# A two-layer trunk on one core: the mixer's convolution, sum banks and norm order re-worked, and the opening re-ordered

## The chip, the cores and the metric

The kernel runs on one core of one Trainium2 chip. A core has TensorE (PE: matrix products, with a separate stream of weight loads), VectorE (DVE), ScalarE (ACT), GpSimd (POOL) and SyncE (SP, which here only starts transfers), each with its own instruction stream, tied together by semaphores. Products are summed in eight banks (`bank[0]` to `bank[7]`, 128 partitions by 512 float32 each). The metric is the device time of one execution in microseconds; the runs of the kernel before took 983.63 us in the median of three (981.81 to 985.16).

## The reference, cut to what matters

`x` is 256 tokens of 1024 float32 values. Two layers, each a mixer and a feed-forward part, then a last norm:

```
h = RMSNorm(x); z = h @ W_in        # columns [x_lru | y_gate | c_q | c_kv | k_rope]
xc = causal_depthwise_conv4(x_lru) + b
r, i = sigmoid(xc @ Wa + ba), sigmoid(xc @ Wx + bx)      # 8 blocks of 64 channels
a = exp(-8 * r * softplus(-lambda)); u = sqrt(1 - a*a) * i * xc
h_t = a_t * h_(t-1) + u_t;  A = h * gelu(y_gate)          # 512 channels
q = RMSNorm(c_q) @ W_uq;  [k|v] = RMSNorm(c_kv) @ W_ukv;  rope on 32 of 96 dims
B = causal softmax attention over 8 heads
x = x + concat(A, B) @ W_out
x = x + FFN(RMSNorm(x))   # layer 0: dense SwiGLU, 2816 wide; layer 1: top-2 of 8 experts, 1792 wide
```

## The kernel before, in words

Every weight is used as a pair of float32r numbers, `w_hi` and `w_lo`, and so is every activation; `three` (L1273) makes a product of three matmuls (L1277 to L1279) into one bank. Weights come in chunks of at most 1 MB: SP loads chunk c into one of seven slots of `raw` as soon as the chunk seven before it is split (`lo_made`), ACT copies it to `w_hi` (`hi`, L664), DVE subtracts to `w_lo` (`lo`, L908), and both have three slots, which PE frees (`used`). The order of the work is written out by hand, for each engine in its own block, and an engine never passes an instruction that waits.

The opening: SP starts `x`, the first chunk of W_in, nine small transfers of parameter rows into `rows`, the positions, and the next chunks. PE first turns the parameter rows (L1368), DVE copies them to `params` (L928), and only then does DVE norm `x` (L914); after it DVE works out the rotary angles (L948 to L966), then splits the first chunk, then the input.

A norm (`rms` on POOL L586, `squares` on ACT, `norm` and `norm_split` on DVE) goes by the two blocks b of 128 tokens: ACT sums the squares, POOL makes 1/sqrt (L590, L591), DVE scales into `xn` (L914), PE turns `xn` (`norm_turn`, L1357), ACT and DVE write `act_hi` (L680) and `act_lo` (L921) from the banks. The sums to which `x` is added stand in banks 0 to 3 (block b in banks 2b and 2b+1).

The mixer of a layer has twelve chunks: 0 and 1 for the latents, 2 and 3 for x_lru, 4 W_uq, 5 W_ukv, 6 and 7 for y_gate, 8 to 11 W_out. ACT copies x_lru to `xl` (L723), and POOL makes the convolution: sixteen multiplications into four tiles (L614, L616), then three additions (L618 to L620), which set `conv_done`. PE runs the heads as a loop over i = 0 to 10 in which the steps of several heads overlap: `qk_turn(i)`, `scores(i-1)`, `p_turn(i-2)` (L1481), `values(i-3)` (L1488 to L1490), and at i = 2 to 5 one `gate_product` each (L1451), whose sums all go to bank 5. In step i = 2 PE waits for `conv_done` ahead of `p_turn(0)`. A gate product waits until ACT has read the one before (`gates_read`). DVE copies the turned queries and keys (L1032) and masks the scores (L1040); ACT makes exponentials (L788), gates (L749), the copies of the probabilities (L797), and the chunk copies 9 and 10 in steps 2 and 6. In step i = 8 the products with W_out begin; those of block 0 are complete first (`first_block_summed`), then those of block 1 (`used`). The experts at the end run as a loop over jobs of 21 chunks.

## Time and profile before

| what | value |
|---|---|
| runs | 983.63 us median (981.81, 983.63, 985.16) |
| profiled execution | 987.18 us, its span 985.4 us |
| PE busy | 903.9 us (92% of the span), granted clock 0.962 |
| DVE, ACT, POOL busy | 714.3 us (72%), 593.9 us (60%), 99.3 us (10%) |
| HBM read | 235.75 MB, 240 GB/s over the span |
| chain that ended last | PE 84%, POOL 6%, DVE 4%, ACT 4%, issue 1% |

The profile is one execution; its span is the time from its first to its last instruction, and 1.8 us lie around it. The span falls into an opening and first mixer (0 to 123 us), the dense feed-forward part (to 321 us), the second mixer (to 439 us), and routing and experts (to the end). "Busy" counts an instruction from its start to its end; matmuls are pipelined, so that a busy PE may still be at half of its clock. The granted clock is 1.00 at 2.4 GHz and 0.50 at 1.2 GHz.

### The profile page before, as it was taken

Reading aid. Unit: us, or ns where it says so; the run is one execution under the profiler, and the core shown is the slowest. Engines: PE = TensorE matmul, PEld = TensorE weight load, DVE = VectorE, ACT = ScalarE, POOL = GpSimd, SP = SyncE. Lnnn points to the kernel's source line nnn. Section 1 sums busy time; section 2 is a strip of 40 time slices with the busy share of each in tenths; the row PEclk is TensorE's granted clock in tenths of the full one; section 3 lists DMA queues with packets and bytes.
Section 4 is the critical chain, followed back from the end, with each engine's and each line's share of the span. In section 5 each row is a group of like instructions: output and inputs, shape, how many; then the busy total and the mean of one; then the engine's idle time right before and its main releaser. Section 6 shows DMA issues by size and latency. Waiting matters only on the chain.

```text
span 985.4 us, 14084 instructions
## 1 busy us (share of the span) xinstructions
PE 903.9 (92%) x4961; PEld 778.0 (79%) x4961; DVE 714.3 (72%) x851; ACT 593.9 (60%) x686; POOL 99.3 (10%) x118
## 2 busy tenths in 40 slices
PE   4966979999999896776999999999999999999995
PEld 4965779999998795664888888888888888888884
DVE  4644555445445464366899999999999999999985
ACT  6536443433443445535677777787777767777773
POOL 1483000000000176210000000000000000000000
PEclk9989989999999798895999999999999999999998
DMA  9503635565553441232699999999999999999971
GB/s 319 202 1 121 231 128 173 179 206 172 191 178 103 165 164 52 85 117 71 207 360 353 353 352 340 355 346 343 353 344 349 355 337 352 341 350 356 345 247 43
DMA packets 174210, 237.35 MB, mean 241 GB/s; under 512 B 9830, under 2 KB 149196, under 8 KB 174172
## 3 DMA queue, kind: packets, MB, share of 16 engines
q1 hardware_dynamic: 173996, 236.27, 70.6%
q0 software_dynamic: 176, 0.56, 0.2%
q8 instruction: 25, 0.41, 0.2%
q14 instruction: 13, 0.11, 0.0%
HBM read 235.75 MB, written 1.05 MB: 240 GB/s over the span
## 4 chain that ended last, share of the span: by engine, by line
PE 84%; POOL 6%; DVE 4%; ACT 4%; issue 1%; SPq 0%; DMA 0%; POOLq 0%; ACTq 0%; DVEq 0%
PE bank L1277 25%; PE bank L1279 25%; PE bank L1278 25%; PE bank L1605 2%; PE bank L1340 1%; PE bank L1451 1%; POOL ta L616 1%; POOL ts L616 1%; DVE w_lo L908 1%; POOL xc L620 1%; ACT pr L788 1%; POOL gg L616 1%; ACT w_hi L664 1%; PE bank L1616 1%; PE bank L1617 1%
## 5 line engine op out<-in xcount | busy, mean ns | idle before, releaser
L908 DVE TENSOR_TENSOR w_lo<-raw,w_hi 128x2048 fp32r<-128x2048 f32 (+2 forms) x225 | 511.6, 2280 | 145.2 <-ACT w_hi L664 144.8
L664 ACT ACTIVATE w_hi<-raw 128x2048 fp32r<-128x2048 f32 (+2 forms) x225 | 426.7, 1901 | 155.9 <-PE bank L1279 153.2
L1277 PE MATMUL bank<-w_hi,act_lo 128*128 128x512 f32 (+1 forms) x544 | 215.7, 397 | 12.3 <-DVE act_lo L1058 7.5
L1279 PE MATMUL bank<-w_hi,act_hi 128*128 128x512 f32 (+1 forms) x544 | 213.7, 393 | 0.0
L1278 PE MATMUL bank<-w_lo,act_hi 128*128 128x512 f32 (+1 forms) x544 | 213.6, 393 | 0.0
L1277 PE MATMUL bank<-act_hi,w_lo 128*128 128x256 f32 x480 | 136.6, 285 | 0.7 <-DVE act_lo L921 0.7
L1277 PE MATMUL bank<-w_hi,sm_lo 128*128 128x512 f32 (+1 forms) x336 | 135.8, 404 | 0.7 <-DVE w_lo L908 0.7
L1278 PE MATMUL bank<-act_lo,w_hi 128*128 128x256 f32 x480 | 135.8, 283 | 0.0
L1279 PE MATMUL bank<-act_hi,w_hi 128*128 128x256 f32 x480 | 135.8, 283 | 0.0
L1277 PEld LDWEIGHTS bank<-w_hi,act_lo 128*128 128x128 f32 x544 | 104.2, 192 | 35.9 <-issue 11.9
L1279 PE MATMUL bank<-w_hi,sm_hi 128*128 128x512 f32 (+1 forms) x336 | 130.8, 389 | 0.0
L1278 PE MATMUL bank<-w_lo,sm_hi 128*128 128x512 f32 (+1 forms) x336 | 130.0, 387 | 0.0
L1279 PEld LDWEIGHTS bank<-w_hi,act_hi 128*128 128x128 f32 x544 | 104.2, 191 | 20.7
L1278 PEld LDWEIGHTS bank<-w_lo,act_hi 128*128 128x128 f32 x544 | 104.3, 192 | 19.8
L1277 PEld LDWEIGHTS bank<-act_hi,w_lo 128*128 128x128 f32 x480 | 92.0, 192 | 2.0 <-issue 1.0
L1278 PEld LDWEIGHTS bank<-act_lo,w_hi 128*128 128x128 f32 x480 | 92.0, 192 | 0.5
L1279 PEld LDWEIGHTS bank<-act_hi,w_hi 128*128 128x128 f32 x480 | 92.0, 192 | 0.0
L590 POOL TENSOR_SCALAR mean<-ssq 128x1 f32<-128x1 f32 x10 | 3.2, 325 | 775.7 <-ACT xn L670 775.7
L1277 PEld LDWEIGHTS bank<-w_hi,sm_lo 128*128 128x128 f32 x336 | 63.6, 189 | 13.5 <-issue 2.1
L1279 PEld LDWEIGHTS bank<-w_hi,sm_hi 128*128 128x128 f32 x336 | 63.0, 188 | 13.8
L1278 PEld LDWEIGHTS bank<-w_lo,sm_hi 128*128 128x128 f32 x336 | 63.4, 189 | 10.8
L484 ACT ACTIVATE sm_hi<-bank 128x256 fp32r<-128x256 f32 x56 | 21.6, 386 | 52.9 <-PE bank L1340 52.9
(220 smaller groups left out, 802.0 us busy)
## 6 DMA issues: line engine op xcount, KB each, us to landing
raw<-in_expert_w_gate SPq DMA_DIRECT2D x112, 512.0 KB, 5.3
raw<-in_expert_w_up SPq DMA_DIRECT2D x112, 512.0 KB, 6.6
raw<-in_expert_w_down SPq DMA_DIRECT2D x112, 512.0 KB, 5.5
raw<-in_dense_w_gate SPq DMA_DIRECT2D x22, 512.0 KB, 3.8
raw<-in_dense_w_up SPq DMA_DIRECT2D x22, 512.0 KB, 4.8
raw<-in_dense_w_down SPq DMA_DIRECT2D x22, 512.0 KB, 4.3
raw<-in_w_in SPq DMA_DIRECT2D x16, 512.0 KB, 6.2
raw<-in_w_out SPq DMA_DIRECT2D x16, 512.0 KB, 5.3
```

The costliest lines, as they stand in the source:

```text
L484: act.activation(sm_hi[:, s % SLOTS, 0, :], bank[6 + s % 2][:, 0:FW], ACT.Copy).then_inc(hidden_hi_made, 1)
L616: ins = pool.tensor_scalar(tap[:, t, :], src, params[:, w:w + 1], None, ALU.mult)
L620: pool.tensor_tensor(xc[:], xc[:], gg[:], ALU.add).then_inc(conv_done, 1)
L664: act.activation(w_hi[:, split_slot(first, c), 0:width], raw[:, raw_slot(first, c), 0:width], ACT.Copy).then_inc(hi_made, 1)
L788: ins = act.activation(pr[:, h % 2, c0:c1], pr[:, h % 2, c0:c1], ACT.Exp, scale=-1.0, bias=nmx[:, h % 2, j:j + 1], accum_out=rs[:, j, h:h ...
L908: dve.tensor_tensor(w_lo[:, s, 0:width], raw[:, raw_slot(first, c), 0:width], w_hi[:, s, 0:width].bitcast(F32), ALU.subtract).then_inc(lo_ ...
L1277: pe.matmul(o, a_l, b_h, start=start, stop=False, **k)
L1278: pe.matmul(o, a_h, b_l, start=False, stop=False, **k)
L1279: return pe.matmul(o, a_h, b_h, start=False, stop=stop, **k)
L1340: ins = pe.transpose(bank[6 + s % 2][:, j * P:(j + 1) * P], h[:, j, :], ident[:])
L1451: ins = pe.matmul(bank[5][:, (t % 2) * SEQ:(t % 2 + 1) * SEQ], gate_bd[:, w, t, :], xc[:, t, :], start=True, stop=True)
L1605: ins = pe.matmul(bank[kt // 4][:, (kt % 4) * P:(kt % 4 + 1) * P], xg[k][:, b, f], s[:, b, :], start=(k == 0 and b == 0 and kt % 4 == 0), ...
```

## The change: what it does

Five things are changed, and each stands in the diff below.

1. **Opening.** The rows 0 to 4 of the parameters are started from ACT's queue, the last four from SP's. The first chunk is loaded, copied and split in two halves with semaphores of their own. DVE norms `x` ahead of copying the parameters, PE turns the parameter rows between the two blocks of `x`; the second chunk's copy and split come between the second and third step of the input's split; angles, softplus and the sine come after chunk 2.
2. **Convolution.** It goes from POOL to DVE, as four multiplications with the bias (`conv(3)`) and three times four multiply-adds into `xc` (`conv(2)`, `conv(1)`, `conv(0)`). PE waits for `conv_done` after `p_turn(0)` and just ahead of the first gate product.
3. **Gate products** of the second half of the channels go to bank 7, those of the first half stay in bank 5, and a gate product waits for the read of the one two before it. ACT's copy of chunk 10 goes from step 6 to step 8; DVE's splits of chunks 8, 9 and 10 go one place later each.
4. **Banks.** In layer 1 all mixer banks are exchanged (0 to 3 with 4 to 7); the dense part sums in banks 4 to 7 and multiplies in 0 to 3; the turned input of each norm goes to the banks that hold no sums then.
5. **Norms between the parts.** Block 0 is added, squared and normed ahead of block 1's addition, and the split of the next chunk 1 comes after block 1's addition (ACT: its copy between the two squares).

```diff
-            load_mix(0, 0, 1)
-            r0 = 0
...
+            _, k, src = next(iter(mix_sources(0)))
+            dst = raw[:, 0, 0:k * ZT].rearrange("p (k n) -> p k n", k=k)
+            sp.dma_start(dst[:, 0:2, :], src[:, 0:2, :]).then_inc(first_half_in, 16)
+            for k in (2, 3):
+                sp.dma_start(dst[:, k:k + 1, :], src[:, k:k + 1, :]).then_inc(landed[0], 16)
+            load_rows(sp, 5, 9)
...
-                pool.wait_ge(conv_input_copied, l + 1)
-                for j, tap in enumerate((ta, gg, ts, xc)):
...
-                pool.tensor_tensor(xc[:], xc[:], gg[:], ALU.add).then_inc(conv_done, 1)
...
             step = stepper(act, a_ch)
+            load_rows(act, 0, 5)
...
+                    act.wait_ge(first_half_in, 16)
+                    act.activation(w_hi[:, 0, 0:2 * ZT], raw[:, 0, 0:2 * ZT], ACT.Copy).then_inc(first_half_hi_made, 1)
+                    act.wait_ge(landed[0], 32)
+                    act.activation(w_hi[:, 0, 2 * ZT:4 * ZT], raw[:, 0, 2 * ZT:4 * ZT], ACT.Copy).then_inc(hi_made, 1)
                     act.wait_ge(params_ready, 1)
-                norm_split(2 * l, l * KT)
+                norm_split(2 * l, l * KT, None if l else lambda: hi(first, 1, 4 * ZT))
+                hi(first, 2)
...
-                    if i == 6:
-                        hi(first, 10)
                     if i == 7:
                         decay(1)
+                    if i == N_HEADS:
+                        hi(first, 10)
...
-                hi(f0, 0)
-                hi(f0, 1)
-                norm(2 * l + 1, lambda b: (mixer_added, NB * l + b + 1))
+                for b in range(NB):
+                    hi(f0, b)
+                    act.wait_ge(mixer_added, NB * l + b + 1)
+                    square(b)
...
+                def conv(j):
+
+                    for t in range(LT):
+                        w = 32 + (l * CONV_W + j) * LT + t
+                        src = xl[:, t, j:j + SEQ]
+                        if j == CONV_W - 1:
+                            cb = 64 + l * LT + t
+                            ins = dve.tensor_scalar(xc[:, t, :], src, params[:, w:w + 1], params[:, cb:cb + 1], ALU.mult, ALU.add)
+                        else:
+                            ins = dve.scalar_tensor_tensor(out=xc[:, t, :], in0=src, scalar=params[:, w:w + 1], in1=xc[:, t, :],
+                                                           op0=ALU.mult, op1=ALU.add)
...
+                dve.wait_ge(conv_input_copied, l + 1)
+                conv(3)
                 lo(first, 6)
...
-                    if i == 2:
+                    if i == 0:
+                        conv(2)
+                        conv(1)
+                    if i == 1:
+                        conv(0)
+                    if i == 3:
                         lo(first, 8)
-                    if i == 4:
+                    if i == 5:
                         lo(first, 9)
...
                 lo(f0, 0)
+                dve.wait_ge(first_block_summed, 2 * l + 1)
+                add_sums(bk, 0, mixer_added)
+                norm(2 * l + 1, 0)
+                dve.wait_ge(used, first + MIX_CHUNKS)
+                add_sums(bk, 1, mixer_added)
                 lo(f0, 1)
...
+                norm(2 * l + 1, 1)
...
                 def gate_product(w, k):
 
-                    if w or k:
-                        pe.wait_ge(gates_read, 4 * l + 2 * w + k)
+                    if w:
+                        pe.wait_ge(gates_read, 4 * l + k + 1)
...
-                        ins = pe.matmul(bank[5][:, (t % 2) * SEQ:(t % 2 + 1) * SEQ], gate_bd[:, w, t, :],
+                        ins = pe.matmul(bk[5 + 2 * k][:, (t % 2) * SEQ:(t % 2 + 1) * SEQ], gate_bd[:, w, t, :],
...
-                    if i == 2:
-                        pe.wait_ge(conv_done, l + 1)
-                        pe.wait_ge(gate_weights_in, 64 * (l + 1))
                     if 2 <= i <= N_HEADS + 1:
                         p_turn(i - 2)
...
+                    if i == 7:
+                        pe.wait_ge(gates_read, 4 * l + 4)
                     if i >= 3:
                         values(i - 3)
+                    if i == 2:
+                        pe.wait_ge(conv_done, l + 1)
+                        pe.wait_ge(gate_weights_in, 64 * (l + 1))
```

How this moves DVE's instructions is shown at three places. `xn` is the normed input, `params` the turned parameters, `yg` the tile in which the angles are made, `qkT` the copied queries and keys, `nmx` the maxima of the scores, `xl` and `xc` the input and the result of the convolution, `xs` the residual stream.

The first is the opening of DVE, before:

```order
L928 COPY params<-bank 128x102
L914 TENSOR_SCALAR xn<-xs,rstd 128x1024 x2
L948 CAST pos_f<-pos_i 128x2
L951 TENSOR_SCALAR yg<-inv,pos_f 128x16 x2
L955 TENSOR_SCALAR yg<-yg 128x32 x2
L957 TENSOR_SCALAR yg<-yg 128x64
L961 SCALAR_TENSOR_TENSOR yg<-yg 128x32 x2
L963 SCALAR_TENSOR_TENSOR yg<-yg 128x64
L964 TENSOR_SCALAR yg<-yg 128x32
L966 TENSOR_SCALAR yg<-yg 128x64
L908 TENSOR_TENSOR w_lo<-raw,w_hi 128x1664
L921 SCALAR_TENSOR_TENSOR act_lo<-bank,params,act_hi 128x256 x8
```

The same place of DVE, after:

```order
L923 TENSOR_SCALAR xn<-xs,rstd 128x1024 x2
L963 COPY params<-bank 128x102
L967 TENSOR_TENSOR w_lo<-raw,w_hi 128x832
L970 TENSOR_TENSOR w_lo<-raw,w_hi 128x832
L937 SCALAR_TENSOR_TENSOR act_lo<-bank,params,act_hi 128x256 x4
L918 TENSOR_TENSOR w_lo<-raw,w_hi 128x1664
L937 SCALAR_TENSOR_TENSOR act_lo<-bank,params,act_hi 128x256 x4
L918 TENSOR_TENSOR w_lo<-raw,w_hi 128x2048
L976 CAST pos_f<-pos_i 128x2
```

The norm stands ahead of the parameters, the angles (from the CAST on) behind the third chunk, and chunk 0 is split in halves.

The second is DVE in the first steps of the heads of layer 0, from its copy for head 0 on, before:

```order
L1032 COPY qkT<-bank 96x512 x2
L1040 ISA pr,nmx<-bank,mask 128x128
L1040 ISA nmx 128x1
L1040 ISA pr,nmx<-bank,mask 128x256
L1040 ISA nmx 128x1
L1032 COPY qkT<-bank 96x512
L1040 ISA pr,nmx<-bank,mask 128x128
L1040 ISA nmx 128x1
L1040 ISA pr,nmx<-bank,mask 128x256
L1040 ISA nmx 128x1
L908 TENSOR_TENSOR w_lo<-raw,w_hi 128x2048
```

The same place of DVE, after:

```order
L1073 COPY qkT<-bank 96x512
L1034 SCALAR_TENSOR_TENSOR xc<-xl,params,xc 128x256 x8
L1073 COPY qkT<-bank 96x512
L1081 ISA pr,nmx<-bank,mask 128x128
L1081 ISA nmx 128x1
L1081 ISA pr,nmx<-bank,mask 128x256
L1081 ISA nmx 128x1
L1034 SCALAR_TENSOR_TENSOR xc<-xl,params,xc 128x256 x4
L1073 COPY qkT<-bank 96x512
L1081 ISA pr,nmx<-bank,mask 128x128
L1081 ISA nmx 128x1
L1081 ISA pr,nmx<-bank,mask 128x256
```

Twelve multiply-adds stand between the copies and masks of heads 0 and 1, and the split of chunk 8 (the L908 row) is no longer behind the mask of head 1.

The third is DVE between the dense part and the second mixer, from the split of the last dense chunk on, before:

```order
L908 TENSOR_TENSOR w_lo<-raw,w_hi 128x2048
L908 TENSOR_TENSOR w_lo<-raw,w_hi 128x1664 x2
L1119 TENSOR_TENSOR xs<-xs,bank 128x512 x4
L914 TENSOR_SCALAR xn<-xs,rstd 128x1024 x2
L921 SCALAR_TENSOR_TENSOR act_lo<-bank,params,act_hi 128x256 x8
```

The same place of DVE, after:

```order
L918 TENSOR_TENSOR w_lo<-raw,w_hi 128x2048
L918 TENSOR_TENSOR w_lo<-raw,w_hi 128x1664
L927 TENSOR_TENSOR xs<-xs,bank 128x512 x2
L923 TENSOR_SCALAR xn<-xs,rstd 128x1024
L927 TENSOR_TENSOR xs<-xs,bank 128x512 x2
L918 TENSOR_TENSOR w_lo<-raw,w_hi 128x1664
L923 TENSOR_SCALAR xn<-xs,rstd 128x1024
L937 SCALAR_TENSOR_TENSOR act_lo<-bank,params,act_hi 128x256 x8
```

Block 0's norm stands ahead of block 1's two additions, and the second chunk's split between block 1's additions and its norm. At the ends of both mixers the rows are the same but for a chunk of 2048.

## Rows read from the trace of the kernel before

**Rows 1.** Windows: length; busy us of PE, PEld, DVE, ACT, POOL; granted clock; DMA.

```profile
16.50:60.90 44.40, 44.40 (x302) 43.04 (x302) 28.12 (x61) 24.16 (x38) 23.53 (x23) 1.00 0.49 176
60.90:67.50 6.60, 0.06 (x1) 0.00 (x0) 4.35 (x6) 0.99 (x4) 6.47 (x2) 0.78 0.00 0
67.50:97.16 29.66, 21.00 (x122) 17.84 (x122) 11.13 (x35) 21.20 (x53) 12.09 (x7) 0.88 0.28 85
97.16:123.02 25.86, 24.29 (x115) 19.94 (x115) 15.91 (x18) 10.80 (x12) 0.00 (x0) 1.00 0.70 238
328.20:334.30 6.10, 6.10 (x18) 5.88 (x19) 4.49 (x7) 2.92 (x5) 0.00 (x0) 0.50 0.00 0
373.70:380.24 6.54, 0.00 (x1) 0.01 (x1) 4.28 (x6) 0.99 (x4) 6.40 (x2) 0.88 0.13 29
380.24:411.77 31.53, 23.29 (x121) 19.59 (x122) 11.15 (x35) 21.19 (x53) 12.08 (x7) 0.81 0.19 61
454.60:985.40 530.80, 512.40 (x2476) 421.01 (x2476) 477.04 (x509) 379.55 (x373) 2.23 (x4) 0.98 0.93 316
```

**Rows 2.** Waits of PE, 0 to 460 us: us in total, times, longest.

```profile
PE bank L1481 <- POOL xc L620: 13.1, 2, 6.5
...
PE bank L1451 <- ACT ta L749: 5.7, 4, 1.5
...
PE bank L1451 <- ACT tb L749: 3.1, 2, 1.5
```

**Rows 3.** Timeline of the opening: start us, us, engine, line, operation, count [idle before].

```profile
5.94 0.25 SPq L536 DMA_DIRECT2D yg<-in_kv_norm  x1
...
9.11 1.59 ACT L664 ACTIVATE w_hi<-raw 128x1664 fp32r<-128x1664 f32 x1 [2.58 <-DMA raw<-in_w_in]
...
9.70 0.40 PE L1368 MATMUL bank<-ident,yg 102*128 102x102 f32 x1 [9.70 <-DMA yg<-in_kv_norm]
...
10.32 1.41 DVE L914 TENSOR_SCALAR xn<-xs,rstd 128x1024 f32<-128x1024 f32 x2
...
11.64 0.16 DVE L948 CAST pos_f<-pos_i 128x2 f32<-128x2 int32 x1
...
13.69 1.89 DVE L908 TENSOR_TENSOR w_lo<-raw,w_hi 128x1664 fp32r<-128x1664 f32 x1
...
16.50 0.69 PE L1277 MATMUL bank<-w_hi,act_lo 128*128 128x416 f32 x1 [1.65 <-DVE act_lo L921]
```

**Rows 4.** Timeline of POOL and PE around the first layer's convolution.

```profile
40.90 5.71 POOL L616 TENSOR_SCALAR ta<-xl,params 128x256 f32<-128x256 f32 x4 [5.31 <-ACT xl L723]
...
63.18 4.26 POOL L620 TENSOR_TENSOR xc<-xc,gg 128x1024 f32<-128x1024 f32 x1
...
67.50 0.90 PE L1481 MATMUL bank<-ident,pr 128*128 128x128 f32 x3 [6.54 <-POOL xc L620]
```

**Rows 5.** Timeline of DVE: two rows of the first mixer.

```profile
61.56 3.69 DVE L908 TENSOR_TENSOR w_lo<-raw,w_hi 128x2048 fp32r<-128x2048 f32 x1
...
99.12 1.22 DVE L1077 SCALAR_TENSOR_TENSOR tb<-ta,tb 128x1020 f32<-128x1020 f32 x1
```

**Rows 6.** Timeline of DVE and PE where one part hands over to the next.

```profile
122.51 2.29 DVE L908 TENSOR_TENSOR w_lo<-raw,w_hi 128x2048 fp32r<-128x2048 f32 x1 [5.86 <-ACT w_hi L664]
...
133.28 0.36 PE L1277 MATMUL bank<-act_hi,w_lo 128*128 128x256 f32 x1 [0.65 <-DVE act_lo L921]
```

**Rows 7.** The same, dense part to second mixer, and second mixer to routing.

```profile
321.35 1.28 DVE L1119 TENSOR_TENSOR xs<-xs,bank 128x512 f32<-128x512 f32 x2 [1.02 <-PE bank L1279]
...
324.76 0.75 DVE L914 TENSOR_SCALAR xn<-xs,rstd 128x1024 f32<-128x1024 f32 x1 [1.46 <-POOL rstd L591]
...
328.19 0.69 PE L1277 MATMUL bank<-w_hi,act_lo 128*128 128x416 f32 x1 [0.65 <-DVE act_lo L921]
...
445.83 0.76 DVE L914 TENSOR_SCALAR xn<-xs,rstd 128x1024 f32<-128x1024 f32 x1 [0.72 <-POOL rstd L591]
...
449.93 0.37 PE L1277 MATMUL bank<-act_hi,sm_lo 128*8 128x256 f32 x1 [1.08 <-DVE act_lo L921]
```

More of the change, by code:

```diff
@@ L896, in _ @@
             outputs(last)
[L897 removed]
+            for b in range(NB):
+                act.wait_ge(scatter_added, last * NB + NB + b + 1)
+                square(b)
         @block.vector
```

233 lines of the change are left out of this document (122 added, 111 removed).

## The prediction

> **What bounds the kernel now.** I read the windows by stage first [rows 1]. From 454.6 us to the end PE is busy 512 of 531 us and the transfers 93% of the time: nothing of the change lies there, and its seven slots of weights are full in time before and after, so what is saved earlier moves the end by as much. The same holds for the dense part, where PE never stands. So the sum is made of the stretches in which PE has nothing to do, or does it at 1.2 GHz, before 454.6 us. The waits of PE [rows 2] say which: 13.1 us in two waits on POOL's last addition of the convolution, and 8.8 us in six waits on ACT's read of a gate product. The windows show the same place twice: 60.9 to 67.5 and 373.7 to 380.2 with PE at 0.06 and 0.00 us busy, and behind each the loop over the heads, 29.66 and 31.53 us long, in which PE is busy 21.0 and 23.3 us at a granted clock of 0.88 and 0.81. The first product of the kernel starts at 16.50 us [rows 3], and at the three hand-overs PE stands for some 7 to 10 us [rows 6, 7]. For each of these I ask what is late next.
>
> **Convolution.** POOL starts it at 40.90 and ends it at 63.18 + 4.26 = 67.44, and PE goes on at 67.50 after 6.54 us without work [rows 4]. On DVE it is four multiplications and twelve multiply-adds of 256 values a row. A multiplication of 1024 takes 0.75 [rows 7], so one of 256 some 0.25; a multiply-add of 1020 takes 1.22 [rows 5], so one of 256 some 0.36: 4 x 0.25 + 12 x 0.36 = 5.3 us a layer. That can be hidden: in the 44.4 us up to 60.9 DVE is idle for 44.4 - 28.1 = 16.3 us [rows 1], four of the pieces stand ahead of chunk 6's split, for whose copy DVE must wait anyway, eight behind the first copy for the heads and four behind the first mask. I have the last of them end at about 60 us, and the first gate product can start at about 61.3 (0.4 us of turning behind 60.9). So both waits go: 2 x 6.54 = 13.1 us. If the cover is gone (each multiply-add twice as dear, 12 x 0.36 = 4.3 us more) conv_done comes 3 us late and the term is 7. I take 13.1, since the durations are those of the same engine and float32 values from the same memory.
>
> **The loop over the heads.** With two banks for the gate products, the six waits of 8.8 us [rows 2] fall away. They can't all be gained: behind them PE waits for ACT's copies of the probabilities. From below I count ACT: 21.20 us of work in the window [rows 1], less 1.9 for chunk 10's copy, which moves behind the point where the W_out products may start (1.59 us for 1664 values a row in rows 3, 2048 here), less some 0.9 for the last head's exponentials, which stand behind that point already, plus the 0.99 us that ACT did in the window ahead, because the loop now follows at once: 19.4 us, and with 0.8 us of start and 0.8 us of DVE's split at the end 21.0 us. From above: 29.66 less the layer's three waits of some 4.5 us is 25.2, and 31.53 less 4.4 is 27.1. Walking through the steps, ACT and DVE in their written order, I come to 22.6 us without any clash, with three places where PE stands 0.6 to 1.9 us. For clashes and a clock that falls in some of these gaps I add 1.6 in layer 0 and 1.9 in layer 1, where before the clock was lower too: 24.2 and 24.5, nearer to the upper rows than to ACT's floor. The terms are 29.66 - 24.2 = 5.5 and 31.53 - 24.5 = 7.0. The W_out products behind, 25.86 us at a clock of 1.00 with PE busy 24.29 [rows 1], stay as they are; the later splits of chunks 8 to 10 have 3 us and more of room in the same walk.
>
> One clash shows in a row: the split of chunk 8 took 3.69 us [rows 5] against 2.29 for the same split elsewhere [rows 6], 1.40 more, while POOL was at its additions (busy 6.47 of the 6.60 us from 60.9 on [rows 1]). The Trainium skill's page "SBUF — State Buffer", section "Who interferes with whom", says that a DVE instruction with two SBUF inputs and a GpSimd instruction that reads SBUF exclude each other for their whole length; this row agrees. By that rule POOL's products for the gelu, which now start just when DVE splits chunk 8, take the place of the convolution as the other party, and only half of the loop's gain would be left; that is the second rival below.
>
> **Opening.** DVE's chain is: norm of x at 10.32 for 1.41, angles from 11.64 to 13.69 = 2.05, split of chunk 0 for 1.89, then the input's split, then PE at 16.50 [rows 3]. After the change the norm is done while the rows are on their way, and the angles are gone from the chain: 1.4 + 2.05 = 3.5 us less, even if the last rows land as late as now (PE turned them at 9.70). They will land earlier (five of nine are no longer ahead of 5.94), but the first chunk is there only at 9.11, and its second half is behind it on ACT (0.8 us) and DVE (0.95 us): at most 0.9 us more. Against it stand ACT's five starts ahead of its table load, some 0.3 us on the first square. I take 3.6, with 1 and 4.5 as ends. DVE's angles, ACT's sine and the copy of chunk 3 come later, but by my walk chunk 3 is split at about 26 us, when the latents, at about 27, are next. The Trainium skill's page "DMA: Bandwidth & Descriptors", section "Issuing engines are not separate DMA queues", says that starting transfers from several engines saves only the sequencer's time. By it the rows' second queue alone gives at most those 0.9 us; the sum above does not rest on more.
>
> **Hand-overs.** Take the dense part to mixer 1 as the measure: block 1's addition at 321.35, its norm 3.41 us later at 324.76, the first product at 328.19, so 6.84 us from the addition [rows 7].
> After mixer 0 PE ends at 123.02 and starts at 133.28, 10.26 us [rows 1, 6], since DVE splits the dense part's second chunk (122.51, 2.29 us) ahead of all additions. Now the addition starts at once (0.14), the split stands behind it, and the norm comes 1.28 + 2.29 = 3.57 us after it instead of 3.41: 0.14 + 6.84 + 0.16 = 7.1, a gain of 3.1. But block 0 is then turned early and alone, PE stands, and I expect the first products at half clock, as at 328.2 to 334.3, where the granted clock is 0.50 for 6.10 us [rows 1]; at 133.28 it was not low. That costs 0 to 3.05 us; I take 2.4, so 0.7 is left.
> After mixer 1 the norm comes at 445.83, 6.59 us after PE's end at 439.24; now 0.14 + 3.57 = 3.7: 2.9 us gained (the first product at 449.93 follows the norm as before, low clock before and after) [rows 7].
> Between the dense part and mixer 1 the change costs. Block 1's addition ran at 321.35 while ACT and POOL worked on block 0; now it stands behind block 0's norm. Block 0's sums end some 12 products ahead of 321.2; 18 products of 416 columns take 6.10 at half clock [rows 1], so one of 512 at full clock 0.21 and twelve 2.5. So the additions start at 318.7, the norm at 318.7 + 3.41 = 322.1 and ends at 322.85, 1.5 us after 321.35: a loss of 1.5, between 0.5 and 2.5.
>
> **Sum.** 3.6 + 13.1 + 5.5 + 7.0 + 0.7 - 1.5 + 2.9 = 31.3 us. The profiled execution took 987.18 us (span 985.4), so it would take 955.9. It lies 3.55 us above the median of the runs; against this, 983.63 - 31.3 = 952.3, and I say 952.
>
> **Rivals.**
> (a) *ACT's floor.* The loop runs at 21.0 us in both layers (6.7 us more gained) and the hand-over after mixer 0 keeps its clock (2.4): 943. For it: PE's and ACT's work would fit. Against: chains between three engines in each step. 0.15, times of 938 to 945.
> (b) *The port and the old chain.* The loop stays at 25.2 and 27.1, and two splits a layer each lose 1.40 to POOL: 28.0 and 29.9, gains of 1.7 and 1.6 in place of 12.5: 961.5. It is the case in which the page's lock decides. For it: the 3.69 row. Against: POOL has 12 us of work in the loop, and DVE is idle for 18 of 30 us there. 0.25, times of 959 to 969.
> (c) *DVE is late instead of POOL.* The multiply-adds cost double and push DVE's first copies and masks: 3 us a layer come back, and with them half of the loop's gain: 952 + 6 + 6 = 964, with an opening that saves only 1 up to 967 or more. 0.05.
> (d) *Slower: the clock.* The six gaps become more but shorter ones, and the clock is not given back in the loop nor in the W_out products, which are 24.29 us busy at 1.00 and would take twice that: over 48 us in two layers against a gain of 31, about 1000. The point from which it decides is 16 us of such products at half clock in each layer. Against it: in the window from 97.16 the clock is 1.00 right behind such gaps. 0.03.
> (e) *Nothing.* PE's wait is only re-labelled, because the heads' chain is equally late in step 2: about 982 to 985. Against: PE's next instruction there ran the moment the addition ended. 0.02.
>
> **Numbers.** The forecast has 0.50 (945 to 959), (a) 0.15, (b) 0.25, (c) 0.05, (d) 0.03, (e) 0.02. A measurement of this kernel can tell about 0.3%, 3 us, from no change. Faster 0.95, same 0.02, slower 0.03. The range from 940 to 966 leaves out the lowest of (a), the top of (b), most of (c), (d) and (e).
>
> **What would show it.** Convolution: PE's wait in step 2 gone, DVE's last multiply-add ended before 61 minus the opening's gain. Loop: from the first turning of probabilities to the first W_out product 24 to 25 us, the largest waits of PE there on ACT's copies; if DVE's splits of chunks 8 and 9 take over 3 us, (b) is at work. Opening: first product at 12.5 to 13.3. Hand-overs, from PE's last product to its next: 7.1 us after mixer 0 with a clock of 0.50 behind it, 8.5 between the dense part and mixer 1, 7.8 before routing. The forecast is wrong if the loop stays above 28 us, or if the experts take longer than before, which would mean that the time saved is given back by transfers.

## The result, and the profile after

The changed kernel takes 947.89 us (median of 4 runs, 947.60 to 948.10) against 984.39 for the kernel before on the same chip (4 runs, 981.81 to 985.85): a ratio of 0.9632, 95% interval 0.9610 to 0.9653, 36.5 us less. The profiled executions took 948.10 and 987.18 us, 39.1 apart. The forecast was 952, with 940 to 966 as its range.

From the page of the kernel after, busy us and share of the span by engine; its mean granted clock is 0.976 (before 0.962):

```profile
PE 890.9 (94%) x4961; PEld 768.7 (81%) x4961; DVE 723.3 (76%) x884; ACT 593.2 (63%) x687; POOL 52.7 (6%) x80
```

Windows of the kernel after, cut at the same events as [rows 1] (length; busy us of PE, PEld, DVE, ACT, POOL; granted clock; DMA share; GB/s):

```profile
12.62:56.81 44.19, 44.19 (x302) 43.22 (x303) 35.59 (x88) 25.07 (x41) 4.23 (x5) 1.00 0.58 208
56.81:78.23 21.42, 17.31 (x123) 14.69 (x122) 13.96 (x41) 19.98 (x56) 13.97 (x7) 1.00 0.30 91
78.23:104.12 25.89, 24.32 (x116) 20.10 (x117) 17.54 (x20) 13.76 (x15) 0.74 (x2) 1.00 0.78 261
111.96:115.60 3.64, 3.64 (x17) 3.64 (x18) 2.88 (x7) 2.92 (x5) 0.00 (x0) 0.50 0.12 39
310.25:313.50 3.25, 3.25 (x9) 3.10 (x10) 2.49 (x7) 2.93 (x5) 0.00 (x0) 0.50 0.02 8
354.13:375.55 21.42, 17.31 (x123) 14.69 (x122) 13.96 (x41) 19.98 (x56) 13.97 (x7) 1.00 0.32 99
414.06:946.10 532.04, 513.68 (x2476) 421.97 (x2476) 477.09 (x509) 379.61 (x373) 2.23 (x4) 0.98 0.93 316
```

The second and sixth rows are the loops over the heads, 21.42 us each where they were 29.66 and 31.53. ACT is busy 19.98 of the 21.42, and the clock is 1.00 where it was 0.88 and 0.81. The first row ends where the first head's probabilities are turned, and there is no window without PE behind it. The last row goes from the router's last product to the end; its work is unchanged, and it is 1.2 us longer than before. That lies at its start: the first 14 products of the experts run at half clock, like the one below, where in the kernel before it was 7, and each takes some 0.2 us more at half clock.

```profile
427.71 0.63 PE L1321 MATMUL bank<-w_lo,act_hi 128*128 128x512 f32 x1
```

Waits of PE up to 430 us in the kernel after (us in total, times, longest):

```profile
PE bank L1405 <- DVE xn L923: 20.7, 5, 7.4
PE bank L1320 <- DVE act_lo L1099: 5.9, 4, 1.6
PE bank L1533 <- ACT pT L804: 4.8, 4, 1.4
PE bank L1320 <- DVE act_lo L937: 4.0, 4, 1.4
```

The 13.1 us on POOL's `xc` and the 8.8 us on ACT's `ta` and `tb` [rows 2] are gone. Inside the loops PE waits for ACT's copies (`pT`), 1.4 us at most, and 1.4 us at their end for DVE's `act_lo`.

Timeline of the kernel after in the opening, around the convolution, and after mixer 0 (start us, us, engine, line, operation, count, idle before):

```profile
9.74 1.01 DVE L967 TENSOR_TENSOR w_lo<-raw,w_hi 128x832 fp32r<-128x832 f32 x1
...
12.62 0.69 PE L1320 MATMUL bank<-w_hi,act_lo 128*128 128x416 f32 x1 [1.40 <-DVE act_lo L937]
...
55.04 0.87 DVE L1034 SCALAR_TENSOR_TENSOR xc<-xl,params,xc 128x256 f32<-128x256 f32 x2
...
57.14 1.03 PE L1503 MATMUL bank<-xc,gate_bd 128*128 128x256 f32 x4
...
60.10 3.80 POOL L626 TENSOR_TENSOR gg<-yg 128x1024 f32<-128x1024 f32 x1 [27.63 <-ACT yg L788]
...
105.52 2.28 DVE L918 TENSOR_TENSOR w_lo<-raw,w_hi 128x2048 fp32r<-128x2048 f32 x1
...
106.87 0.98 POOL L608 TENSOR_SCALAR mean<-ssq 128x1 f32<-128x1 f32 x1 [4.63 <-ACT xn L672]
...
109.34 1.97 PE L1405 MATMUL bank<-ident,xn 128*128 128x128 f32 x8 [4.18 <-DVE xn L923]
...
111.96 0.55 PE L1320 MATMUL bank<-act_hi,w_lo 128*128 128x256 f32 x1 [0.65 <-DVE act_lo L937]
```

The first product starts at 12.62 instead of 16.50 [rows 3]. The last multiply-add of the convolution ends at 55.9, and the first gate product starts at 57.14 without waiting, where PE stood for 6.54 us [rows 4]. The last two rows answer to [rows 6]: PE ends at 104.12 and goes on at 111.96.

Stage by stage, from the starts of the first and last products of each (profiled executions, us; a plus is time gained):

| stage | before | after | gained | forecast |
|---|---|---|---|---|
| start to first product | 16.50 | 12.62 | 3.88 | 3.6 |
| front of mixer 0, to the first turned probabilities | 51.00 | 44.19 | 6.81 | 6.54 |
| loop, mixer 0 | 29.66 | 21.42 | 8.24 | 5.5 |
| W_out products, mixer 0 | 25.86 | 25.89 | 0.0 | 0 |
| mixer 0 to dense, and dense (clock at its start) | 198.13 | 197.35 | 0.78 | 0.7 |
| dense to mixer 1 | 7.04 | 8.78 | -1.74 | -1.5 |
| front of mixer 1 | 52.05 | 43.88 | 8.17 | 6.54 |
| loop, mixer 1 | 31.53 | 21.42 | 10.11 | 7.0 |
| W_out products, mixer 1 | 27.47 | 25.87 | 1.60 | 0 |
| mixer 1 to router | 10.69 | 8.50 | 2.19 | 2.9 |
| router to end | 535.47 | 536.18 | -0.71 | 0 |

The column sums to 39.3, the difference of the spans (985.4 and 946.1). The forecast missed 8.0 us of it, and 5.9 of these lie in the two loops.

### The profile page after: what moved, and what is told of

The parts are those of the page before. It is cut to its first block, busy times and chain, and to the rows that moved or that the text cites. A ratio compares the mean times of both kernels' runs of the same rounds, so it can differ in the third digit from the quotient of the medians.

```text
span 946.1 us, 14084 instructions
## 1 busy us (share of the span) xinstructions
PE 890.9 (94%) x4961; PEld 768.7 (81%) x4961; DVE 723.3 (76%) x884; ACT 593.2 (63%) x687; POOL 52.7 (6%) x80
## 4 chain that ended last, share of the span: by engine, by line
PE 89%; DVE 4%; ACT 4%; issue 1%; POOL 1%; ACTq 0%; POOLq 0%; DVEq 0%
PE bank L1320 28%; PE bank L1322 27%; PE bank L1321 27%; PE bank L1658 2%; PE bank L1383 1%; PE bank L1669 1%; PE bank L1670 1%; ACT pr L795 1%; ACT xn L672 1%; DVE w_lo L918 1%; DVE xs L927 1%; POOL mean L608 0%; DVE xn L923 0%; ACT w_hi L668 0%; DVE act_lo L937 0%
## 5 line engine op out<-in xcount | busy, mean ns | idle before, releaser
L918 DVE TENSOR_TENSOR w_lo<-raw,w_hi 128x2048 fp32r<-128x2048 f32 (+3 forms) x224 | 507.2, 2270 | 128.5 <-ACT w_hi L668 128.2
L668 ACT ACTIVATE w_hi<-raw 128x2048 fp32r<-128x2048 f32 (+3 forms) x224 | 425.2, 1902 | 143.4 <-PE bank L1322 142.9
L1321 PEld LDWEIGHTS bank<-w_lo,sm_hi 128*128 128x128 f32 x336 | 63.4, 189 | 10.7
```

The source lines that it names most:

```text
L668: act.activation(w_hi[:, split_slot(first, c), 0:width], raw[:, raw_slot(first, c), 0:width], ACT.Copy).then_inc(hi_made, 1)
L918: dve.tensor_tensor(w_lo[:, s, 0:width], raw[:, raw_slot(first, c), 0:width], w_hi[:, s, 0:width].bitcast(F32), ALU.subtract).then_inc(lo_ ...
L1321: pe.matmul(o, a_h, b_l, start=False, stop=False, **k)
```

## Experiments

Each kernel is the one after with one thing changed, unless said otherwise. All were timed against the kernel before on their chip.

| kernel | median us (range) | ratio to before, 95% | against after's 947.9 |
|---|---|---|---|
| convolution on POOL | 959.96 (959.66 to 962.63) | 0.9737 (0.9711 to 0.9762) | +12.1 |
| one gate bank | 961.29 (959.27 to 961.52) | 0.9742 (0.9716 to 0.9768) | +13.4 |
| one gate bank, gaps filled | 956.83 (956.34 to 957.66) | 0.9709 (0.9683 to 0.9735) | +8.9 |
| all three chunks at old places | 956.41 (955.50 to 957.37) | 0.9705 (0.9678 to 0.9732) | +8.5 |
| chunk 10 alone at its old places | 953.08 (952.18 to 956.85) | 0.9665 (0.9630 to 0.9701) | +5.2 |
| old opening | 951.63 (950.24 to 952.73) | 0.9649 (0.9623 to 0.9675) | +3.7 |
| rows on SP alone | 949.08 (947.63 to 950.83) | 0.9634 (0.9596 to 0.9672) | +1.2 |
| old norm order, three places | 948.43 (947.84 to 949.01) | 0.9620 (0.9596 to 0.9644) | +0.5 |
| old norm order, dense to mixer 1 | 944.45 (944.23 to 945.70) | 0.9580 (0.9545 to 0.9615) | -3.4 |
| gaps between norms filled | 942.39 (941.00 to 945.11) | 0.9569 (0.9539 to 0.9598) | -5.5 |
| the last two, and the opening filled | 940.75 (940.30 to 943.39) | 0.9542 (0.9507 to 0.9577) | -7.1 |
| gaps at mixer 1, router and gather filled too | 935.07 (935.02 to 935.27) | 0.9486 (0.9460 to 0.9512) | -12.8 |

The five undone parts (convolution, bank, chunk places, opening, norm order) cost 12.1 + 13.4 + 8.5 + 3.7 + 0.5 = 38.2 us one by one, and the whole change gained 36.5. The last column compares times from different chips. The chips agree: each loop over the heads lasts 21.4 us in every kernel that leaves it alone. The time of the kernel before varies more, from 981.81 to 990.24 us over all chips; differences of the ratios, which carry that variation, would make the five parts 29 us. So the last column is good to some 2 us a row, and the sum no proof that the parts add up.

### One gate bank

```diff
-                    if w:
-                        pe.wait_ge(gates_read, 4 * l + k + 1)
+                    if w or k:
+                        pe.wait_ge(gates_read, 4 * l + 2 * w + k)
...
-                        ins = pe.matmul(bk[5 + 2 * k][:, (t % 2) * SEQ:(t % 2 + 1) * SEQ], gate_bd[:, w, t, :],
+                        ins = pe.matmul(bk[5][:, (t % 2) * SEQ:(t % 2 + 1) * SEQ], gate_bd[:, w, t, :],
```

> The kernel after, with all four pairs of gate products in one bank again, each pair waiting for ACT's read of the pair before; the convolution stays on DVE. Theory 1 (the second bank brought the loop over heads to ACT's floor): the waits for ta and tb come back, 5.7 and 3.1 us over both layers, so 947.9 + 8.8 = 956 to 957 us, and loops of about 26 us in place of 21.4. Theory 2 (the loop's gain over the forecast came from the clock at its start, which the stall ahead of the loop had lowered): the waits that come back are 3 to 5 us, 951 to 953 us. Theory 3 (the later place of chunk 10 did it): under 1 us, 948 to 949 us.

961.29 us, above all three. Timeline of PE in this kernel at the second and third pair of gate products, and the windows of its two loops:

```profile
63.21 2.07 PE L1503 MATMUL bank<-xc,gate_bd 128*128 128x256 f32 x4 [2.51 <-ACT ta L756]
65.08 0.63 PE L1512 MATMUL bank<-ident,xn 128*96 128x128 f32 x2
...
69.34 1.88 PE L1503 MATMUL bank<-xc,gate_bd 128*128 128x256 f32 x4 [1.53 <-ACT ta L756]
71.02 0.63 PE L1512 MATMUL bank<-ident,xn 128*96 128x128 f32 x2
...
56.55:87.18 30.63, 22.34 (x122) 18.58 (x122) 14.20 (x41) 20.27 (x56) 13.99 (x7) 0.83 0.24 71
362.78:390.36 27.58, 19.24 (x122) 16.32 (x122) 14.14 (x41) 20.16 (x56) 13.98 (x7) 0.94 0.24 77
```

The waits are back, 5.5 us a layer, longer than in the kernel before. And the same four products that take 1.03 us at the full clock take 2.07 and 1.88, two transposes 0.63 instead of 0.38: PE runs at 1.2 GHz behind these waits. It does not behind every one: in layer 1 the four products take 1.60 us behind the first wait and 1.13 behind the other two. The loops are 9.2 and 6.2 us longer than 21.42 (15.4 in sum; the rest of this execution was 1.9 us shorter). Waits and clock are both in this, so the next kernel takes them apart.

### One gate bank, with PE kept busy in its waits

Against the kernel with one gate bank:

```diff
+                        for _ in range((0, 22, 13, 13)[2 * w + k]):
+                            pe.transpose(bk[7][:, 0:P], ident[:], ident[:])
                         pe.wait_ge(gates_read, 4 * l + 2 * w + k)
```

> The kernel with one gate bank (961.3 us), and ahead of each of its three waits a layer TensorE transposes the identity into an unread bank, 22, 13 and 13 times (0.11 us each), about as long as it waited. Theory 1 (what the one bank costs over its waits is the clock that they bring down): the loop's transposes and score products run at the full clock, 3.3 us less TensorE time a layer by the two kernels' busy times of 20.57 and 17.31 us, 954 to 956 us. Theory 2 (ACT is what the loop waits for, and time saved on TensorE only lengthens its waits): 959.5 to 961.5 us. Theory 3 (the extra transposes delay the loop): 962 us or more.

956.83 us, 4.5 less than with one bank, a little above what theory 1 asked. Its loops, and one of its fillers:

```profile
59.78 2.57 PE L1506 MATMUL bank<-ident 128*128 128x128 f32 x22
62.46 1.13 PE L1509 MATMUL bank<-xc,gate_bd 128*128 128x256 f32 x4
...
55.80:81.87 26.07, 22.84 (x170) 20.02 (x170) 14.11 (x41) 20.15 (x56) 14.01 (x7) 1.00 0.24 72
358.39:384.46 26.07, 22.84 (x170) 20.03 (x170) 14.11 (x41) 20.16 (x56) 14.01 (x7) 1.00 0.26 81
```

The clock is 1.00 and both loops last 26.07 us. The fillers hold nothing up: the second gate products start 6.66 us after the loop does, with them and without. So one bank costs 26.07 - 21.42 = 4.65 us a layer by its waits, and 4.6 and 1.5 us more by the clock that they bring down. The kernel before paid both: for the same loop PE was busy 21.00 and 23.29 us [rows 1], 17.31 after.

### Convolution back on POOL

```diff
+                pool.wait_ge(conv_input_copied, l + 1)
+                for j, tap in enumerate((ta, gg, ts, xc)):
...
-                dve.wait_ge(conv_input_copied, l + 1)
-                conv(3)
```

> The kernel after, with the convolution back on POOL (16 multiplies and 3 additions; POOL waits for its own end before it squares the gate branch) and DVE's 16 instructions of it gone; two gate banks, opening and norms as after. Theory 1 (the convolution's place costs the wait alone): 947.9 us and 5.5 to 6.5 us of PE wait in each layer: 959 to 961 us. Theory 2 (a stall also lowers the granted clock of what follows it, as the one-bank kernel showed with 13.4 us for 11.2 us of waits): 961 to 964 us, and the first head after the stall at the lower clock. Theory 3 (DVE, freed of 6.4 us a layer, lets POOL go faster): 952 to 957 us.

959.96 us: the size of theory 1, with the mark of theory 2 in the trace. The wait now stands behind the first turned probabilities, not ahead of them as in the kernel before. PE in this kernel behind it:

```profile
61.60 2.08 PE L1512 MATMUL bank<-xc,gate_bd 128*128 128x256 f32 x4 [4.32 <-POOL xc L638]
63.47 0.64 PE L1521 MATMUL bank<-ident,xn 128*96 128x128 f32 x2
```

The wait is 4.3 us in both mixers, less than expected, because POOL's last addition took 2.35 us and not 4.26 [rows 4]: DVE's split of chunk 8 no longer falls beside it. 6.54 less 1.91 for that, and less 0.33 for the turning that now stands ahead, is 4.30. The half clock makes up for that; the loops are 6.3 and 8.0 us longer than 21.42 in this execution, which took 962.63 us, 2.7 above the median. So of the 6.54 us that PE waited in each mixer before, 1.9 came from the place of that split and not from the convolution's engine. Theory 3 expected POOL to be faster, and it was, but by the split's place.

### Old places of the loop's chunks

All three chunks, as the diff shows; then chunk 10 alone, without the middle piece on chunks 8 and 9:

```diff
-                    if i == N_HEADS:
+                    if i == 6:
                         hi(first, 10)
...
-                    if i == 3:
+                    if i == 2:
                         lo(first, 8)
-                    if i == 5:
+                    if i == 4:
                         lo(first, 9)
...
                 o_split(0)
+                lo(first, 10)
```

> The kernel after, with the copies and splits of the loop's chunks at their old places: ACT copies chunk 10 in the seventh turn of the loop in place of the ninth, DVE splits chunks 8, 9 and 10 one turn, one turn and one instruction earlier. Theory 1 (the second gate bank brought the loop to ACT's floor and the places matter little): 947.5 to 949 us. Theory 2 (the place of chunk 10's copy, 1.9 us on ACT inside the loop, is what the loop was longer by): the loop takes 23 us or more in place of 21.4 in both layers, 950.5 to 952 us.

> The kernel after, with chunk 10 alone at its old places: ACT copies it in the seventh turn of the loop and DVE splits it right behind the first split of the heads' output; chunks 8 and 9 as after. Theory 1 (the copy's 1.9 us inside the loop, on the engine that sets its length, and the half clock of the first W_out products behind the longer wait for their input): most of the 8.5 us by which the kernel with all old places was slower, 953 to 956 us, with 12 products at 0.43 us in place of 0.23. Theory 2 (the split of chunk 9 beside POOL's gelu, 4.14 us in place of 2.29, is what cost there): 948 to 950 us. Theory 3 (the copy alone, without a clock behind it): 951 to 952 us.

956.41 and 953.08 us. The first is above both of its theories: the places are worth 8.5 us, of which chunk 10 brings 5.2. ACT in the kernel with chunk 10 early, then PE in it, where the W_out products start:

```profile
73.21 1.90 ACT L668 ACTIVATE w_hi<-raw 128x2048 fp32r<-128x2048 f32 x1
...
79.81 0.56 PE L1320 MATMUL bank<-w_hi,act_lo 128*128 128x512 f32 x1 [2.18 <-DVE act_lo L1099]
80.17 0.63 PE L1321 MATMUL bank<-w_lo,act_hi 128*128 128x512 f32 x1
80.60 0.63 PE L1322 MATMUL bank<-w_hi,act_hi 128*128 128x512 f32 x1
```

The same place in the kernel after:

```profile
78.23 0.47 PE L1320 MATMUL bank<-w_hi,act_lo 128*128 128x512 f32 x1 [1.37 <-DVE act_lo L1099]
78.54 0.40 PE L1321 MATMUL bank<-w_lo,act_hi 128*128 128x512 f32 x1
```

The copy's 1.90 us lies on ACT, which sets the loop's length: the loops are 23.23 and 23.21 us. And PE waits 2.18 instead of 1.37 us for the first W_out product, behind which eight products (twelve in layer 1) start 0.43 us apart instead of 0.23: the W_out stage is 1.6 and 2.4 us longer. That is the slowest of its four executions, 3.8 us above their median; of the 5.2 us of the median the two loops are 3.6, and the clock can have only the rest. The medians leave 3.3 us to the other two chunks, with runs that spread over 4.7 us. The traces show 1.3 us of it in the loops (23.88 and 23.87 us with all three early), where DVE's split of chunk 9 took 4.14 us beside POOL (below). The two chunks were not tried one by one.

### The opening

```diff
-            load_rows(act, 0, 5)
...
-            load_rows(sp, 5, 9)
+            load_rows(sp, 0, 9)
```

This is the second kernel; the first has the whole opening of before.

> The kernel after, with the opening of before: nine parameter rows on SP's queue behind the whole first chunk, parameters turned first, angles before the first split, softplus and second copy in their old places. Theory 1 (the 3.88 us by which the first product came earlier are kept to the end): 951.5 to 952 us, first product at 16.5 us. Theory 2 (part of it is only moved, since what follows waits for chunks that arrive at the same time): 948.5 to 950 us. Theory 3 (angles and softplus later cost something in the first products that the old order does not): the 3.88 us less that, 950 to 951 us.

> The kernel after, with all nine parameter rows issued by SP behind the first chunk's three parts, and none by ACT; everything else of the opening stays. Theory 1 (the second queue of issues is not what the opening gained by: nine issues end at about 6.5 us and land by 9, when TensorE has just turned the first block): 947.5 to 948.3 us, first product at 12.6 us. Theory 2 (the rows are the last to arrive, and five issues of 0.45 us each come later): 949.5 to 950.5 us, first product at 14.5 us. Theory 3 (ACT, free of five issues, starts its squares sooner): 946.5 to 947.3 us.

951.63 and 949.08 us. With the old opening the first product stands at 15.99 us, 3.4 us later, and what follows stays 3.1 to 3.6 us later up to the end: theory 1. With all rows on SP, PE turns the rows at 9.59 instead of 9.14 and starts its products 0.5 us later:

```profile
6.39 0.25 SPq L384 DMA_DIRECT2D yg<-in_kv_norm  x1
...
9.59 0.43 PE L1409 MATMUL bank<-ident,yg 102*128 102x102 f32 x1 [0.55 <-DMA yg<-in_kv_norm]
...
13.13 0.43 PE L1319 MATMUL bank<-w_hi,act_lo 128*128 128x416 f32 x1 [1.59 <-DVE act_lo L936]
```

Its runs spread over 3.2 us, so its time tells nothing; the trace gives the second queue 0.5 of the 3.9 us. Even that is one trace: ten of the traced kernels with the opening of the kernel after start their products between 12.56 and 12.72 us, but the one of 944.45 us below starts them at 13.53, its rows being turned at 10.00. The rest is left to the halved first chunk and to the order of DVE's and ACT's work, which were not undone by themselves. The rule of the Trainium skill's page "DMA: Bandwidth & Descriptors", section "Issuing engines are not separate DMA queues", agrees: it says that several issuing engines save only the time of issuing, and 0.5 us is no more than that.

### The order of the norms

At all three places, then at dense to mixer 1 alone (the diff shows DVE's part of the second; ACT makes both copies ahead of its squares):

```diff
-                    add_sums(bank[4:], 0, dense_added)
-                    norm(2, 0)
-                    dve.wait_ge(used, FIRST["mix", 1])
-                    add_sums(bank[4:], 1, dense_added)
-                    lo(FIRST["mix", 1], 1, 4 * ZT)
+                    lo(FIRST["mix", 1], 1, 4 * ZT)
+                    dve.wait_ge(first_block_summed, 2)
+                    add_sums(bank[4:], 0, dense_added)
+                    dve.wait_ge(used, FIRST["mix", 1])
+                    add_sums(bank[4:], 1, dense_added)
+                    norm(2, 0)
                     norm(2, 1)
```

> The kernel after, with the old order at all three hand-overs: both chunks copied and split, both blocks added, then both blocks normed. Theory 1 (the new order gains at mixer to dense and at mixer to router, and loses at dense to mixer 1, by the stage times 2.4 + 2.2 - 1.9 = 2.7 us, and the half clock at dense's start gives back about 1 to 2 of it): 949 to 950.5 us. Theory 2 (the new order is worth nothing in sum, for POOL's mean takes 0.98 us beside the moved split): 947.5 to 948.5 us. Theory 3 (the half clock after a split gap costs more than the gap gains): 945 to 947 us.

> The kernel after, with the old order at the hand-over from the dense layer to mixer 1 alone (both copies and splits, both additions, both norms); mixer to dense and mixer to router stay in the new order. Theory 1 (the stages of the kernel with the old order at all three places add up): 1.7 us in the hand-over and 1.6 us in the front of mixer 1, where the products start at the full clock sooner: 947.9 - 3.3, so 944 to 945.5 us. Theory 2 (the hand-over alone, 1.7 us, the clock being chance): 946 to 946.5 us. Theory 3 (no gain): 947.5 us or more.

948.43 us, no difference that can be told, and 944.45 us, a gain. The stages say why the first is a draw. With the old order, mixer 0 to dense takes 10.2 us instead of 7.84 and mixer 1 to router 10.7 instead of 8.50; but dense to mixer 1 takes 7.04 instead of 8.78, and the front behind it 42.32 instead of 43.88, since its products start at the full clock (1.00 in the 3.25 us from 310.09, 0.50 in the kernel after). The front of mixer 0, which the edit does not touch, was 1.0 us shorter in this execution too, its first products having run at the full clock. Gains and losses of this one edit cancel; taking it back at that one place keeps the gains. Why the clock is up there is open: the kernel before has the same order, and its products started at 0.50 [rows 1].

The dense part starts at half clock with the old order too. Its first product in the first of these kernels, behind an idle gap of 5.74 us (5.77 in the kernel before) and 16 transposes:

```profile
113.33 0.55 PE L1322 MATMUL bank<-act_hi,w_lo 128*128 128x256 f32 x1 [0.65 <-DVE act_lo L939]
```

In the kernel before this product took 0.36 us [rows 6]. So it does not take the new order for the dense part to start at the low clock.

### PE kept busy in the gaps

```diff
+                    if b and k:
+                        keep_busy((0, 34, 27, 34)[k], NORM_BANK[k] ^ 4)
                     pe.wait_ge(block_normed, NB * k + b + 1)
```

(`keep_busy(n, b)`: n transposes of the identity into bank b)

> The kernel after, and between the transposes of the two normed blocks TensorE transposes the identity into a bank that nobody reads: 34 times (0.11 us each) after each mixer, 27 times after the dense layer. Theory 1 (the half clock after each hand-over is due to TensorE standing idle there): the second block's 8 transposes take 1.04 us in place of 1.97, and the products behind them start at the full clock, where 3.6 us (dense) and 3.3 us (mixer 1) stood at half: 2.7 + 2.5 + 1.2 us gained, 941 to 943 us. Theory 2 (the clock falls whatever TensorE does there): 947.5 to 948.5 us. Theory 3 (the extra transposes hold up the second block or slow DVE's and ACT's work beside them): 949 to 951 us.

942.39 us: theory 1. After mixer 0 in this kernel:

```profile
104.22 3.88 PE L1402 MATMUL bank<-ident 128*128 128x128 f32 x34
...
108.57 1.09 PE L1411 MATMUL bank<-ident,xn 128*128 128x128 f32 x8 [0.47 <-DVE xn L923]
...
110.94:114.58 3.64, 3.64 (x30) 3.64 (x31) 2.87 (x7) 2.95 (x5) 0.00 (x0) 1.00 0.15 51
```

The second block's transposes take 1.09 us instead of 1.97, and in the 3.64 us behind them PE starts 30 products instead of 17, at a clock of 1.00. Work that computes nothing gains 5.5 us.

The next kernel has the old order at dense to mixer 1 as well, 17 fillers ahead of the first norm there in place of the 27 between the blocks, and 15 and 13 in the opening:

> The kernel after with three things: the old order at dense to mixer 1; the transposes of the identity that keep TensorE busy after both mixers (34 times) and now also ahead of the first normed block at mixer 1 (17 times); and such transposes in the opening, 15 ahead of the first normed block and 13 behind the second. Theory 1 (each gap costs its half clock, and nothing else changes): 942.4 us less 2.5 us at mixer 1, less 1 to 2 us in the opening: 938 to 939.5 us. Theory 2 (the opening is set by transfers and DVE, and the clock there is not to be had): 939.5 to 941 us. Theory 3 (a kernel that is busy at full clock in these places is throttled somewhere else): 942 us or more.

940.75 us: in the range of theory 2. The first product stands at 12.56 us, no earlier than without fillers. The products behind it take 0.35 us, where the first eleven of the kernel after take 0.55 (half clock); but they take 0.35 as well in the kernel with the old norm order and in six others that have no filler there. So no run shows that the opening gained by its fillers. At mixer 1 the clock was lost again. PE there in this kernel:

```profile
303.36 1.09 PE L1416 MATMUL bank<-ident,xn 128*128 128x128 f32 x8 [1.12 <-DVE xn L924]
305.73 0.69 PE L1321 MATMUL bank<-w_hi,act_lo 128*128 128x416 f32 x1 [1.28 <-DVE act_lo L938]
...
307.60 0.55 PE L1323 MATMUL bank<-w_hi,act_hi 128*128 128x416 f32 x1
```

And in the kernel with the old order at this place and no filler (944.45 us):

```profile
304.82 1.10 PE L1406 MATMUL bank<-ident,xn 128*128 128x128 f32 x8 [2.04 <-DVE xn L924]
...
307.04 1.09 PE L1406 MATMUL bank<-ident,xn 128*128 128x128 f32 x8 [1.12 <-DVE xn L924]
309.40 0.42 PE L1321 MATMUL bank<-w_hi,act_lo 128*128 128x416 f32 x1 [1.28 <-DVE act_lo L938]
309.67 0.35 PE L1322 MATMUL bank<-w_lo,act_hi 128*128 128x416 f32 x1
```

The same two gaps of 1.12 and 1.28 us are followed by products of 0.55 us (half clock) in the first and of 0.35 (full clock) in the second, which even stood 2.04 us more ahead of them. So the length of a single gap does not tell whether the clock falls. The last kernel is the one of 940.75 us and fills the gaps that were left at mixer 1 and around router and gather, not the short waits inside the mixers:

> The kernel with the old order at dense to mixer 1 and the transposes of the identity that keep TensorE busy (940.75 us), with such transposes in the gaps that were still open: 8 between the two normed blocks and 9 behind them at mixer 1; 12 ahead of the router product, 3 and 17 between its transposes, 16 ahead of the gather of tokens and 20 behind it. Theory 1 (the clock falls after idle gaps and stays up where they are filled, here too): mixer 1's first products at the full clock, 1.5 us; the gather's 32 products in 1.9 in place of 3.6 us, the first expert products at full clock, 2 to 4 us: 934 to 937 us. Theory 2 (in the router DVE's chain of small operations sets the time, and only the gather and the products behind it gain): 937 to 939 us. Theory 3 (a clock held up through all gaps is taken back later, in the experts): 940 us or more.

935.07 us: theory 1. The first page row of this kernel, and its windows (start of mixer 1; router, gather and first expert products; from the transposes behind the router to the end, which overlaps the one above):

```profile
PE 899.3 (96%) x5159; PEld 778.4 (83%) x5159; DVE 723.1 (77%) x884; ACT 593.4 (64%) x687; POOL 52.5 (6%) x80
...
305.58:308.83 3.25, 3.25 (x17) 3.21 (x18) 2.48 (x7) 2.94 (x5) 0.00 (x0) 1.00 0.00 0
403.71:430.00 26.29, 25.70 (x182) 21.42 (x183) 20.89 (x78) 16.49 (x23) 0.00 (x0) 1.00 0.27 85
410.30:933.30 523.00, 511.17 (x2507) 420.41 (x2506) 474.20 (x491) 377.71 (x371) 2.24 (x4) 0.99 0.95 321
```

From router to end it takes 529.6 us instead of 536.2. Of these 6.6 us, 3.7 lie ahead of the first expert product (the gather's 32 products take 1.96 us where they took 3.6, the router's 24 take 3.1 instead of 4.1), and 2.9 behind it, where the 14 products at half clock are gone. The time saved is not taken back in the experts: theory 3 falls. It is the fastest kernel here, 12.8 us ahead of the change under study and 50.5 ahead of the kernel before it.

## Why the prediction was right, and where it was not

- **Convolution: right.** Both waits went, DVE had room (its pieces took 6.4 us a layer, 5.3 forecast), and the two fronts are 6.8 and 8.2 us shorter for 6.54 each. DVE's last piece ended at 55.9, 1.2 us ahead of the gate product. That the undoing run costs 12.1 us for the 13.1 forecast is partly luck: its two waits are 8.6 us, 3.8 of the 13.1 belonged to the place of chunk 8's split, and the rest of its cost is clock.
- **Opening: right.** 3.6 forecast, 3.88 in the trace, 3.7 by undoing it; the queue's share was held to under 0.9, and 0.5 is what one trace shows.
- **Loop over the heads: mechanism right, size wrong.** The term was 5.5 + 7.0; it measured 8.24 + 10.11. The step that failed is the addition of "1.6 in layer 0 and 1.9 in layer 1" for clashes and a falling clock, and choosing a value "nearer to the upper rows than to ACT's floor". Neither addition came: both loops are 21.42 us, 0.4 above the floor of 21.0. The walk through the steps, 22.6 us without a clash, was itself 1.2 too long; at which step is not shown. The upper rows (25.2 and 27.1) held the half clock of the old waits, which I took for work. The runs put a price on it: in the kernel with one bank 4.65 us of waits a layer, and 4.6 and 1.5 us of clock on top. Moving chunk 10 was booked in ACT's floor at 1.9 us a layer; it was worth 1.8 in each loop and 5.2 in all. An estimate from these runs: 4.65 for the bank, 1.8 for chunk 10 and 0.65 for chunks 8 and 9 make 7.1 of the 8.24 and 10.11 us, and leave 1.1 and 3.0 to the clock of 0.88 and 0.81 that the loops had before.
- **W_out products of mixer 1: missed.** "Stay as they are" held for mixer 0; in mixer 1 their clock rose from 0.94 to 1.00, 1.6 us. The experts lost 1.2 us to the clock at their start; the forecast had named longer experts as a sign that transfers give the time back, but the DMA share is 0.93 before and after. The front of mixer 1 gained 1.6 us beyond its wait in the same way: its half clock lasted 3.25 us, not 6.10.
- **Hand-overs: right in sum, one reason wrong.** 0.7, -1.5 and 2.9 were forecast, 0.8, -1.7 and 2.2 came. In both mixer hand-overs POOL's one-element mean took 0.98 us instead of 0.19, which was not in the sum. After mixer 0 the gap shrank by 2.4 us for 3.1, and the lower clock behind it cost 1.6 for 2.4, so the two misses cancel. The reason given for that clock, block 0 turned early and alone, is not borne out: with the old order it was as low. Why the kernel before had the full clock there is open.
- **Port rival (b): the lock is there, on the other side.** DVE's split of chunk 8 took 2.29 us; POOL's product for the gelu, started 0.24 us behind it, took 3.80 where it had been 1.89. No engine waits for POOL in the loop.
- **Median against profile.** I took 31.3 off the median of 983.63; the traces gave 39.3, the medians of four runs each 36.5, since before's profiled execution lay 2.8 us above its median of four. So the time forecast is only 4.1 us off where the sum is 8.0 short: half of that nearness is luck, from a sum read off a slow execution and taken off a median. Rival (a), at 943, was hardly farther from the result than the forecast: the loops did reach ACT's floor.

## What to carry to other kernels

When a wait of TensorE is removed, count what ran at 1.2 GHz behind it as part of the wait: with one gate bank that was as much again in one layer, and a third as much in the other. Take the lower bound of the engine that sets a loop seriously once the gaps left in it are short. And where an engine has to stand between two products, harmless work in a bank that nobody reads can be worth more than a cleverer order: 12.8 us here for some 200 transposes and one reordering, of which the reordering alone is 3.4.

## What the runs showed of the hardware

**The clock and the spread of the runs.** The kernel before varied from 982.97 to 990.24 us over nine runs, with mean granted clocks from 0.968 down to 0.959, the lowest in the slowest run; the last kernel varied from 935.02 to 935.27 over five, at 0.996 and 0.997. The same gaps do not always bring the clock down: 1.12 and 1.28 us were followed by 1.00 in one kernel and by 0.50 in another. That filled gaps are what steadies a kernel is not shown: the kernel after, at 0.976 and with its gaps open, kept within 0.5 us over four runs, and the one with three gaps filled varied from 941.00 to 945.11, its clock from 0.990 to 0.983. What the runs do show is that time and clock move together.

**One instruction waits for the whole of the other.** POOL's 3.80 us row above starts at 60.10, inside DVE's split of 59.86 to 62.15; the 2.05 us of overlap and its own 1.89 make 3.94. POOL's mean of one element starts at 106.87 and ends at 107.85, when the split (105.52 + 2.28) has just ended. In the kernel with all chunks at their old places the roles are changed, and DVE, which came second, pays:

```profile
62.28 2.35 POOL L628 TENSOR_TENSOR gg<-gg,yg 128x1024 f32<-128x1024 f32 x1
...
62.63 4.14 DVE L918 TENSOR_TENSOR w_lo<-raw,w_hi 128x2048 fp32r<-128x2048 f32 x1
```

Two us of POOL's instruction are left at 62.63, and 2.0 + 2.29 = 4.3. The Trainium skill's page "SBUF — State Buffer", section "Who interferes with whom", calls this an exclusive lock, and these rows agree; that a one-element instruction waits just as long is what I had not reckoned with.
